# Query and key sums of squares as two rounded passes, placed one slot later, with single lifts in the up-projection

**Profile.** The page is one execution under the profiler, slowest core; times in us unless marked ns, Lnnn a source line. Parts: engine busy times, 40 slices in busy tenths (PEclk is TensorE's granted clock), DMA queues, the critical chain, the costliest instruction groups (busy, mean ns, idle before and its releaser), DMA issues.

```text
span 911.0 us, 18111 instructions
## 1 busy us (share of the span) xinstructions
PE 899.7 (99%) x7054; PEld 858.4 (94%) x7054; DVE 637.0 (70%) x1071; ACT 585.5 (64%) x1045; POOL 0.2 (0%) x4
## 2 busy tenths in 40 slices
PE   8999999999999999999999999999999999999998
PEld 7998998999999999999999989999999999999998
DVE  7785887768777776766665658876687667666552
ACT  7678756678666667745554588566686666675331
POOL 0000000000000000000000000000000000000000
PEclk9999999999999999999999999999999999999999
DMA  8654343343444343445455544334425344445562
GB/s 332 260 188 142 134 142 132 109 139 129 140 141 142 138 148 128 145 149 192 166 195 185 186 155 169 119 119 161 158 93 186 128 151 145 149 171 185 187 201 78
DMA packets 22997, 143.83 MB, mean 158 GB/s; under 512 B 2560, under 2 KB 4736, under 8 KB 6528
## 3 DMA queue, kind: packets, MB, share of 16 engines
q1 hardware_dynamic: 22768, 142.64, 44.0%
q10 hardware_dynamic: 144, 0.04, 0.0%
HBM read 140.57 MB, written 2.10 MB: 157 GB/s over the span
## 4 chain that ended last, share of the span: by engine, by line
PE 89%; ACT 7%; DVE 2%; issue 1%; DMA 1%; SPq 0%; ACTq 0%; DVEq 0%
PE dense L725 25%; PE dense L727 24%; PE dense L726 24%; PE s_ps L889 4%; PE o_ps L924 4%; ACT w_hi L1014 2%; PE norm_ps L845 2%; PE t_ps L905 2%; DVE w_lo L1319 1%; ACT qw L1087 1%; DMA x<-xt_dram 1%; PE swap_ps L860 0%; ACT sq L1084 0%; PE norm_ps L727 0%; PE swap_ps L727 0%
## 5 line engine op out<-in xcount | busy, mean ns | idle before, releaser
L725 PE MATMUL dense<-h_hi,w_hi 128*128 128x272 f32 (+2 forms) x1440 | 427.1, 297 | 1.5 <-DVE h_lo L1299 0.9
L727 PE MATMUL dense<-h_hi,w_lo 128*128 128x272 f32 (+2 forms) x1440 | 412.6, 287 | 0.0
L726 PE MATMUL dense<-h_lo,w_hi 128*128 128x272 f32 (+2 forms) x1440 | 410.6, 285 | 0.0
L1319 DVE TENSOR_TENSOR w_lo<-raw,w_hi 128x1024 fp32r<-128x1024 f32 (+1 forms) x257 | 313.3, 1219 | 88.4 <-ACT w_hi L1014 82.3
L1014 ACT ACTIVATE w_hi<-raw 128x1024 fp32r<-128x1024 f32 (+1 forms) x257 | 271.3, 1056 | 68.7 <-PE dense L727 53.9
L725 PEld LDWEIGHTS dense<-h_hi,w_hi 128*128 128x128 f32 x1440 | 271.3, 188 | 8.2 <-issue 3.8
L726 PEld LDWEIGHTS dense<-h_lo,w_hi 128*128 128x128 f32 x1440 | 271.5, 189 | 1.3
L727 PEld LDWEIGHTS dense<-h_hi,w_lo 128*128 128x128 f32 x1440 | 271.1, 188 | 0.0
L725 PE MATMUL dense<-y_hi,w_hi 128*128 128x272 f32 (+1 forms) x500 | 143.1, 286 | 2.3 <-ACT q_st L1059 1.3
L727 PE MATMUL dense<-y_hi,w_lo 128*128 128x272 f32 (+1 forms) x500 | 142.7, 285 | 0.0
L726 PE MATMUL dense<-y_lo,w_hi 128*128 128x272 f32 (+1 forms) x500 | 142.4, 285 | 0.0
(11 more groups left out here) (161 smaller groups left out, 813.4 us busy)
## 6 DMA issues: line engine op xcount, KB each, us to landing
raw<-w_stream_dram SPq DMA_DIRECT2D x128, 1024.0 KB, 4.8
out_dram<-x SPq DMA_DIRECT2D x8, 256.0 KB, 6.3
x<-xt_dram SPq DMA_DIRECT2D x3, 544.0 KB, 8.9
raw<-w_stream_dram SPq DMA_DIRECT2D x3, 512.0 KB, 7.5
con<-consts_dram SPq DMA_DIRECT2D x1, 984.0 KB, 7.4
x<-xt_dram SPq DMA_DIRECT2D x2, 272.0 KB, 4.8
raw<-w_stream_dram SPq DMA_DIRECT2D x2, 256.0 KB, 4.6
d_w<-consts_dram SPq DMA_DIRECT2D x2, 256.0 KB, 5.1
```

The lines of the kernel that those rows point to most:

```text
L725: nc.tensor.matmul(ps, whi, xhi, start=first, stop=False)
L726: nc.tensor.matmul(ps, whi, xlo, start=False, stop=False)
L727: return nc.tensor.matmul(ps, wlo, xhi, start=False, stop=last)
L1319: signal(nc.vector.tensor_tensor(w_lo[:, g % RING, 0:n], raw[:, e % RAW, CHUNK * half:CHUNK * half + n], w_hi[:, g % RING, 0:n].bitcast(F3 ...
```

**Old kernel.**

| | before |
|---|---|
| median of 3 runs (lowest to highest) | 913.06 us (912.99 to 913.24) |
| the profiled execution's own time | 912.77 us |
| its span in the profile | 911.0 us |
| TensorE matmuls busy | 899.7 us (99%) |
| TensorE weight loads busy | 858.4 us (94%) |
| VectorE busy | 637.0 us (70%) |
| ScalarE busy | 585.5 us (64%) |
| chain that ended last, by engine | TensorE 89%, ScalarE 7%, VectorE 2%, issue 1%, DMA 1% |

**Task.**

```python
def rms_norm(x, w):
    y = x32 * lax.rsqrt(jnp.mean(x32 * x32, axis=-1, keepdims=True) + EPS)
    return (y * w).astype(x.dtype)

# A: 4 heads with two maps of 64 each     B: 4 query and 2 key heads of 128
q = rms_norm(q_raw.reshape(b, l, A_HEADS, 2, A_QK_DIM), q_norm_w)
k = rms_norm(k_raw.reshape(b, l, A_HEADS, 2, A_QK_DIM), k_norm_w)
# C: latents, then an up-projection, 128 plain and 64 rotary columns a head
q = jnp.einsum('blr,rn->bln', c_q, w_uq)
kv = jnp.einsum('blr,rn->bln', c_kv, w_ukv)
q_rope = apply_rope(rms_norm(q[..., C_NOPE:], q_norm_w[C_NOPE:]), cos, sin)
k_rope = apply_rope(rms_norm(kr_raw, k_norm_w[C_NOPE:]), cos, sin)
# all branches: scores, softmax, values, gates; then x = x + y @ W_out
```

**Modification.** The 22 single sums of squares (per layer: four query and four key tiles of branch A, the rotary key and two rotary query tiles of branch C) go as two fp32r matmuls, a rounded high part and the remainder. The high part is a further copy on ScalarE, the remainder a further subtraction on VectorE. The 14 sums of head pairs, the sums of the latents and those of branch A's output stay as they were. The sums and finishes of branch A move one slot on, the rotary key's stages too; the bank of the sums counts as free with the logarithm. The up-projection's tiles are lifted by stages of their own, for its first three chunks with the split of weights between the first tile and the second; one split per layer (slot 18) comes 0.98 of a slot earlier. Small buffers (lambda sums, epsilon, the scaled subnorm weight, the statistics' columns) share places, which changes no work of note.

```diff
-                 lift=0.6, up_out=0.705, split=0.71, x_square=0.72, y_gate=0.73, y_lat=0.72, lam_exp=0.793, v_out=1.297)
+                 lift=0.6, up_out=0.705, up_next=0.715, split=0.71, x_square=0.72, y_gate=0.73, y_lat=0.74, lam_exp=0.793, v_out=1.297)
...
-MOVED = {**{("lift", l, 3, 0): -0.55 for l in range(DEPTH)},
+MOVED = {**{("lift", l, 3, 0): -0.55 for l in range(DEPTH)}, **{("split", l, 18): -0.98 for l in range(DEPTH)},
...
                 if kind in ("aq", "ak"):
                     at(s, ("rope_pre", l, kind, i0 + j, j))
-                    at(s, ("rope_stat", l, kind, i0 + j))
-                    at(s + 1, ("rope_fin", l, kind, i0 + j))
+                    at(s, ("sq_low", "rope", l, kind, i0 + j))
+                    at(s + 1, ("rope_stat", l, kind, i0 + j))
+                    at(s + 2, ("rope_fin", l, kind, i0 + j))
...
-        at(s + 8, ("rope_pre", l, "kr", 0, None))
-        at(s + 9, ("rope_stat", l, "kr", 0))
-        at(s + 10, ("rope_fin", l, "kr", 0))
+        at(s + 9, ("rope_pre", l, "kr", 0, None))
+        at(s + 9, ("sq_low", "rope", l, "kr", 0))
+        at(s + 10, ("rope_stat", l, "kr", 0))
+        at(s + 11, ("rope_fin", l, "kr", 0))
...
-            at(s + 4 + c, ("up_out", l, c))
+            for j in range(UP_TILES[c]):
+                at(s + 4 + c, ("up_next" if c < 3 and j else "up_out", l, c, j))
...
-            taken |= {pair_slot(p) + 4, pair_slot(p) + 5}
+            taken |= {pair_slot(p) + 5, pair_slot(p) + 6}
...
+        def two(ps, table, hi, lo):
+
+            nc.tensor.matmul(ps, table, hi, start=True, stop=False)
+            return nc.tensor.matmul(ps, table, lo, start=False, stop=True)
+
         def norm_free(*stage):
             n = norm_order[stage]
             if n:
-                pe.wait_ge(rn_ready, n)
+                pe.wait_ge(norm_taken, n)
...
             if key in PAIRED:
-                pe.wait_ge(summed, sum_no[("rope", l, key, i)])
+                sums = nc.tensor.matmul(norm_ps[:, t0:L], halves, sq[:, 2 * half, t0:L], start=True, stop=True)
             else:
-                pe.wait_ge(pre_done, pre_no[("rope_pre", l, key, i)])
...
+                sums = two(norm_ps[:, t0:L], halves_r, sq_hi[:, half, t0:L], sq_lo[:, half, t0:L])
             sums.then_inc(stat_done, 1)
...
+            link(nc.scalar.activation(sq[:, 2 * half, t0:L], src, ACT.Square))
+            link(nc.scalar.activation(qw[:, half, t0:L], src, ACT.Copy, scale=pcol(l, key)))
+            signal(nc.scalar.activation(sq_hi[:, half, t0:L], sq[:, 2 * half, t0:L], ACT.Copy),
+                   pre_done, pre_no[("rope_pre", l, key, i)])
...
+            signal(nc.scalar.activation(rn[:, t0:L], norm_ps[:, t0:L], ACT.Ln, scale=1.0 / width, bias=eps_c[:, 0:1]),
+                   norm_taken, n + 1)
             signal(nc.scalar.activation(out_, rn[:, t0:L], ACT.Exp, scale=-0.5), rn_ready, n + 1)
...
+        def sq_low(what, *of):
...
+            signal(nc.vector.tensor_tensor(sq_lo[:, half, t0:L], sq[:, 2 * half, t0:L],
+                                           sq_hi[:, half, t0:L].bitcast(F32), ALU.subtract), summed,
+                   sum_no[(what, *of)])
```

More of the change, by code:

```diff
@@ L64, in lambda_init @@
     return 0.8 - 0.6 * math.exp(-0.3 * layer)
+UP_TILES = (2, 2, 2, 4, 3)
 def pair_slot(p):
@@ L126 @@
                  y_split=0.66, xscale=0.283, sub_pre=0.439, x_out=0.55, p_out=0.56, gate=0.65, s_exp=0.579,
-                 lift=0.6, up_out=0.705, split=0.71, x_square=0.72, y_gate=0.73, y_lat=0.72, lam_exp=0.793, v_out=1.297)
-AT_VECTOR = dict(sq_sum=0.2, rope_mid=0.25, s_max=-0.418, lam_dot=-0.35, sub_fin=-0.345, rope_fin=-0.34, lat_fin=0.055, head_out=0.17,
+                 lift=0.6, up_out=0.705, up_next=0.715, split=0.71, x_square=0.72, y_gate=0.73, y_lat=0.74, lam_exp=0.793, v_out=1.297)
+AT_VECTOR = dict(sq_sum=0.2, sq_low=0.2, rope_mid=0.25, s_max=-0.418, lam_dot=-0.35, sub_fin=-0.345, rope_fin=-0.34, lat_fin=0.055, head_out=0.17,
                  y_split=0.75, pool=0.266, xscale=0.283, gate=0.7, s_scale=0.491, x_out=0.512, rescale=0.55,
                  x_add=0.614, split=0.71, lam_out=0.82, y_gate=0.76, y_lat=0.72)
-MOVED = {**{("lift", l, 3, 0): -0.55 for l in range(DEPTH)},
+MOVED = {**{("lift", l, 3, 0): -0.55 for l in range(DEPTH)}, **{("split", l, 18): -0.98 for l in range(DEPTH)},
          ("split", 1, 56): 0.54, ("lift", 1, 2, 1): 0.49, ("lift", 0, 22, 0): -0.39, ("split", 1, 102): 0.87,
@@ L215, in make_plan @@
             at(s, ("rope_pre", l, key, i, None))
-            if key in PAIRED:
-                at(s, ("sq_sum", "rope", l, key, i))
+            at(s, ("sq_sum" if key in PAIRED else "sq_low", "rope", l, key, i))
             at(s + 1, ("rope_stat", l, key, i))
@@ L289, in build @@
     sq = sb("sq", [128, 4, L])
+    sums_of = sb("sums_of", [128, 256], F32R)
+    sq_hi = sb("sq_hi", [128, 2, L], F32R)
+    sq_lo = sb("sq_lo", [128, 2, L], F32R)
     qw = sb("qw", [128, 2, L])
@@ L303, in build @@
     lam_in = v_st[:, 0, 0:DEPTH * 256]
[L304 to L308, removed]
+    lam_sum = v_st[:, 1, 0:DEPTH * 2]
+    neg_lam, eps_c, one_c = stat[:, 2:2 + DEPTH], stat[:, 6:7], stat[:, 7:8]
     dense = [bank("dense0"), bank("dense1")]
@@ L318, in build @@
     ident, ones, halves = const("ident", 128), const("ones", 128), const("halves", 128)
+    ones_r, halves_r = sums_of[:, 0:128], sums_of[:, 128:256]
     def pcol(l, name, i=0):
@@ L379, in build @@
     lam_ready, lam_exp = sem("lam_ready"), sem("lam_exp")
+    ones_ready = sem("ones_ready")
     tails_zero = sem("tails_zero")
     summed, rotated = sem("summed"), sem("rotated")
-    UP_TILES = 13
+    norm_taken = sem("norm_taken")
     def up_tiles(c):
-        return [2, 2, 2, 4, 3][c]
+        return UP_TILES[c]
     def up_no(c, j):
@@ L488, in build @@
             scaled_no[stg[1:]] = len(scaled_no) + 1
-        if stg[0] == "sq_sum":
+        if stg[0] in ("sq_sum", "sq_low"):
             sum_no[stg[1:]] = len(sum_no) + 1
@@ L839, in rope_stat @@
             t0 = rope_from(l, key)
+            pe.wait_ge(summed, sum_no[("rope", l, key, i)])
+            norm_free("rope_stat", l, key, i)
+            half = parity("rope_stat", l, key, i)
             if key in PAIRED:
-                pe.wait_ge(summed, sum_no[("rope", l, key, i)])
+                sums = nc.tensor.matmul(norm_ps[:, t0:L], halves, sq[:, 2 * half, t0:L], start=True, stop=True)
             else:
-                pe.wait_ge(pre_done, pre_no[("rope_pre", l, key, i)])
-            norm_free("rope_stat", l, key, i)
-            sums = nc.tensor.matmul(norm_ps[:, t0:L], halves, sq[:, 2 * parity("rope_stat", l, key, i), t0:L],
-                                    start=True, stop=True)
+                if (l, key) == (0, "kr"):
+                    pe.wait_ge(ones_ready, 1)
+                sums = two(norm_ps[:, t0:L], halves_r, sq_hi[:, half, t0:L], sq_lo[:, half, t0:L])
             sums.then_inc(stat_done, 1)
@@ L914, in pv @@
             if branch == "c":
-                pe.wait_ge(up_taken, UP_TILES * (l + 1))
+                pe.wait_ge(up_taken, sum(UP_TILES) * (l + 1))
             else:
@@ L985, in lambda_exp @@
             signal(nc.scalar.activation(lam_sum[:, :], lam_sum[:, :], ACT.Exp), lam_exp, 1)
+            act.wait_ge(s_const, 16)
+            nc.scalar.activation(sums_of[:, :], con[:, CC["ones"]:CC["ones"] + 256], ACT.Copy).then_inc(ones_ready, 1)
         def x_tile(l, kt):
@@ L1040, in lift, with up_out @@
                    scaled_no[(l, p, j)])
[L1042 to L1059, removed]
+        def up_out(l, c, j):
+            ps = wait_tile(act, l, "up", c, j)
+            q0 = first_query(l)
+            if c < 2:
+                i, out_ = 2 * c + j, q_st[:, 2 * c + j, q0:L]
+                free = (scores_ready, store_free(l, "c", "q", i))
+            elif c == 2:
+                out_, free = c_st[:, 6 + j, q0:L], (scores_ready, store_free(l, "c", "q", j))
+            elif c == 3:
+                out_, free = k_st[:, j, :], (scores_ready, store_free(l, "c", "k", j))
+            else:
+                n = K_BLOCKS[j][1]
+                out_, free = v_st[0:n, j, :], (pv_done, sums_before[store_free(l, "c", "v", 3)])
+            if free[1]:
+                act.wait_ge(*free)
+            src = ps[0:K_BLOCKS[j][1], :] if c == 4 else ps[:, 0:L - q0] if c < 3 else ps[:, 0:L]
+            signal(nc.scalar.activation(out_, src, ACT.Copy), up_taken, sum(UP_TILES) * l + up_no(c, j))
         def buffers_free(*stage):
@@ L1113, in inverse_root @@
                 act.wait_ge(fin_done, fins_before[fin_stage])
-            link(nc.scalar.activation(rn[:, t0:L], norm_ps[:, t0:L], ACT.Ln, scale=1.0 / width, bias=eps_c[:, 0:1]))
+            signal(nc.scalar.activation(rn[:, t0:L], norm_ps[:, t0:L], ACT.Ln, scale=1.0 / width, bias=eps_c[:, 0:1]),
+                   norm_taken, n + 1)
             signal(nc.scalar.activation(out_, rn[:, t0:L], ACT.Exp, scale=-0.5), rn_ready, n + 1)
@@ L1182, in s_exp @@
```

(37 more changed lines are left out.)

**Forecast.** TensorE was taken to set the time, busy 899.7 of 911.0 us. From 913.06, minus 4.5 for cheaper sums, minus 1.0 for lifts, plus 1.2 for added work, gives 908.8 us; 8 times in 10 between 907.0 and 911.8.

**After the run.** New time over old: 1.0026, so close to no change.

The changed kernel takes 915.34 us (median of 21 runs, 913.87 to 917.07) against 912.97 us (912.66 to 913.66): a ratio of 1.0026, 95% interval 1.0020 to 1.0032. It is 2.4 us slower, with less work on TensorE. The runs form steps by TensorE's mean granted clock: five executions at 1.00 take 913.87 to 914.20 us, thirteen at 0.998 take 915.21 to 915.82, three at 0.996 take 916.49 to 917.07. The profiled execution (913.96 us, span 912.2) is one at 1.00, so its trace shows the loss without what the clock adds.

The account below looks back on a forecast made before the run.

Parts of the forecast that it names:

- what the later slot does: Branch A's sums, one slot on: they leave the wait for the squares; no separate time was counted for it.
- What is added: 22 copies on ScalarE (11.7 us) and 22 subtractions on VectorE (10.1 us), mostly in idle time; 1.2 us charged.
- What is removed: On TensorE, two fp32r passes (0.25 us) replace each fp32 sum (0.46 us): about 4.5 us saved for 22.
- The single lifts: In the up-projection, passes wait 0.68 and 0.49 us for unlifted banks; lifting tiles separately returns 1 us over both layers.
- The way to the other side: ScalarE and VectorE set the pace: 7.3 of 21.8 us added reaches the chain, 915.9 us; slower by over 0.2%: chance 0.07.

**Why the prediction was wrong.**

Forecast was 908.8 us, 4.2 us faster; measured was 2.4 us slower.

**The main cause** of the slower time is the order of VectorE's queue after branch A's sums and finishes moved one slot on, in one place of layer 1. The finish of branch A's fourth query tile, five operations and 2.3 us, came to stand ahead of the scaling of the next two key tiles, where a finish of 0.9 us had stood; a split of weights (1.2 us) stands between in both kernels. ScalarE idled 3.56 us for that scaling with the lift of the turned probabilities queued behind, and TensorE waited 2.74 us at 678 us. With only that scaling moved ahead of the finish and the split, and every operation kept, the kernel took 912.35 instead of 915.34 us. The Trainium skill's page "PSUM — Partial Sum Buffer", section "Engine vs sequencer instructions", says that ScalarE's and VectorE's queues are strictly first in, first out; this trace agrees, with 3.56 us in which ScalarE had a copy whose input was there and did not start it. That place is 3.0 of the 6.5 us between forecast and result.

**The failed step: what the later slot does.** The prediction said that it "takes branch A's sums out of the wait for the squares" and charged nothing for it. It looked at the stage that moved and not at what that stage now stands in front of. The shift alone, on the kernel before, made it 916.39 us, with a wait of 1.90 us at the same place and nothing added. As the plan stands it could not be left out either: the changed kernel with the old slots took 922.02 us, as the sums waited 9.5 us for their low parts.

**What that step left out: the clock.** The wait can cost twice. In the trace of the changed kernel with branch C's sums back in fp32, the same wait of 2.7 us was followed by some 3 us at half the clock (1.2 GHz), which cost about 1.4 us more. The changed kernel's mean clock was below 1.00 in 16 of 21 runs, though its one trace, at 1.00, cannot show where it fell; with the scaling moved it was 1.000 or 0.999 in all 11. Of the 3.0 us regained, 1.8 us remain between the runs at clock 1.00 alone (medians 914.16 and 912.35), and the other 1.2 go with the clock.

**What is added** was right in kind and too small in size. A copy took 0.43 us (forecast 0.53) and a subtraction 0.44 (0.46), but the 1.2 us charged for all waits fell short: behind each up-projection ScalarE runs without a gap for some 15 us, and there alone TensorE lost 1.5 to 1.7 us a layer. Two added copies are 0.9 us of ScalarE's work there. About 1 us a layer is work that the prediction did not count: the rotary key's later slot moved its square and weighted copy into this stretch, from ahead of the lifts of values. This is read from the traces and was not tried alone. The six conversions of branch C do not pay: with these sums back in fp32 the kernel took 914.59 us, 0.75 us less.

**What is removed** was right: a sum delays the passes behind it by 0.25 us where it was 0.46. The Trainium skill's page "FP8 and Floating Point Precision", section "TensorE Precision Notes", counts four passes for true fp32; the trace comes near it, as 0.46 us are 3.7 times the 0.125 us of one fp32r pass. Over 22 sums that is the 4.5 us forecast, but much of it was given back where TensorE waited for another engine.

**The single lifts** were undercounted and then lost. All waits inside the up-projection went, and its end came 1.4 to 1.6 us earlier in each layer where 1 us was counted for both. ScalarE paces the stretch behind, so TensorE merely reached the next wait sooner, and by 88 us in layer 0 and 550 us in layer 1 nothing of it was left.

**The way to the other side** that the prediction named, a third of the added work on the chain and 915.9 us, came near the measured time by chance. With all the added work kept and one stage moved, the kernel took 912.35 us.

The balance is not complete: with the scaling moved the kernel is level with the one before (ratio 0.9994, interval 0.9985 to 1.0003). A wait of 0.87 us for a head's output and one of 0.94 us for probabilities at 614 to 618 us follow the same pattern, since another finish stands ahead of that output on VectorE, but that place was not tried by itself, and the second of these waits was 0.40 us in the kernel before. The earlier split of slot 18, the rotary key's later slot and the bank that counts as free with the logarithm were not tried alone. Smaller losses, one of them from 212 to 235 us, were not followed.

**What to carry to other kernels.**

When a stage moves in a fixed plan, price what it now stands in front of on its own engine, and follow that to the engine whose queue waits for it; an average busy share of 70% says nothing about it. Work taken from the pacing engine and given to others pays only where the others have slack, so convert piece by piece and leave out the pieces in stretches where the helper runs without a gap. If one stall appears, try the order of the stages there before giving up the change: here two numbers in the plan were worth 3.0 us.

**What was not expected of the hardware.**

Single waits of 1.90 us (the shift alone, all five runs at a mean clock of 0.998) and of 2.74 us (16 of 21 runs below 1.00) went with a lower clock in a kernel that keeps TensorE busy 98% of the time; with the scaling moved, and the longest wait in this region at 0.69 us, the mean clock stayed at 0.999 or above. In the trace of the changed kernel with the old slots, each of two waits of 2.8 us was followed by about 3 us at half the clock. The same kernel fell in some executions and not in others, which spread its runs over 3.2 us, where the kernel before spread over 1.0.
